# A gated-delta layer in tiles: state work over levels 0 to 3 of the next tile, preparation at levels 4 and 5

## What was changed

The two TensorE functions `values` and `outputs` are divided in two each, and their parts are placed one by one over levels 0 to 3 of the next tile. The preparation of the tile that follows is placed at levels 4 and 5. ScalarE's and VectorE's orders are changed to match. `pairs` on VectorE becomes `key_pairs` (before level 5) and `query_pairs` (after the scaling); `decayed_q` and `left_keys` follow there. One wait is new: `in_tile_values` of a tile's first chunk waits for `decayed_q` of the next tile. The operations and their sizes are the same as before.

```diff
 TensorE
-                def values(i, n):
+                def in_tile_values(i, n):
                     r = rows_of(i)[n]
                     pe.wait_ge(b_u, 2 * i + 2)
+                    if n == 0:
+                        pe.wait_ge(b_att, 2 * i + 3)
                     for h in range(HB_):
                         nc.tensor.matmul(both(0, P)[r, h, :], b_Uv[r, h, :], b_vt[r, i % 2, h, :], start=(h % 4 == 0), stop=False)
+
+                def state_values(i, n):
+                    r = rows_of(i)[n]
                     pe.wait_ge(b_wc, i + 1)
...
-                def outputs(i, n):
+                def state_outputs(i, n):
                     r = rows_of(i)[n]
                     if 2 * i + n >= 1:
                         pe.wait_ge(b_oc, 2 * i + n)
                     for h in range(HB_):
                         nc.tensor.matmul(misc[3][:, h * CHUNK:(h + 1) * CHUNK], b_S[:, h, :], b_eg[:, i % 2, h, r], start=(h == 0), stop=False)
+
+                def in_tile_outputs(i, n):
+                    r = rows_of(i)[n]
                     pe.wait_ge(b_kv, i + 1)
...
                 for i in range(QT + 1):
-                    for k in range(levels_of(i)):
-                        above(i, k)
-                        if i >= 1 and k == 0:
-                            values(i - 1, 0)
-                        elif i >= 1 and k == 1:
-                            outputs(i - 1, 0)
-                        elif i >= 1 and k == 2:
-                            outputs(i - 1, 1)
-                        elif k == 3:
-                            turn_v(i + 1)
-                        elif k == 4:
-                            decays(i + 1)
-                        if k >= 1:
-                            below(i, k)
-                        if i >= 1 and k == 1:
-                            values(i - 1, 1)
-                        elif k == 2:
-                            turn_k(i + 1)
-                        elif k == 3:
-                            products(i + 1)
+                    above(i, 0)
+                    if i >= 1:
+                        in_tile_values(i - 1, 0)
+                        state_values(i - 1, 0)
+                    above(i, 1)
+                    if i >= 1:
+                        state_outputs(i - 1, 0)
+                    below(i, 1)
+                    if i >= 1:
+                        in_tile_outputs(i - 1, 0)
+                    if i == QT:
+                        in_tile_values(i - 1, 1)
+                        state_values(i - 1, 1)
+                        old_weights(i)
+                        break
+                    above(i, 2)
+                    if i >= 1:
+                        in_tile_values(i - 1, 1)
+                    below(i, 2)
+                    if i >= 1:
+                        state_values(i - 1, 1)
+                    above(i, 3)
+                    if i >= 1:
+                        state_outputs(i - 1, 1)
+                    below(i, 3)
+                    if i >= 1:
+                        in_tile_outputs(i - 1, 1)
+                    above(i, 4)
+                    turn_k(i + 1)
+                    below(i, 4)
+                    turn_v(i + 1)
+                    above(i, 5)
+                    products(i + 1)
+                    below(i, 5)
+                    decays(i + 1)
                     old_weights(i)
-                outputs(QT - 1, 1)
+                state_outputs(QT - 1, 1)
+                in_tile_outputs(QT - 1, 1)
 ScalarE
                     copy_Z(i, 1)
                     if i >= 1:
                         copy_o(i - 1, 0)
+                    if i == QT:
                         copy_V(i - 1, 1)
-                    if i < QT:
-                        copy_Z(i, 2)
-                        if i >= 1:
-                            copy_o(i - 1, 1)
-                        copy_k(i + 1)
-                        copy_Z(i, 3)
-                        exp_pairs(i + 1)
-                        copy_v(i + 1)
-                        copy_Z(i, 4)
-                        exp_tokens(i + 1)
-                        copy_Z(i, 5)
+                        copy_w(i)
+                        break
+                    copy_Z(i, 2)
+                    if i >= 1:
+                        copy_V(i - 1, 1)
+                    copy_Z(i, 3)
+                    if i >= 1:
+                        copy_o(i - 1, 1)
+                    copy_Z(i, 4)
+                    copy_k(i + 1)
+                    exp_pairs(i + 1)
+                    copy_v(i + 1)
+                    copy_Z(i, 5)
+                    exp_tokens(i + 1)
                     copy_w(i)
 VectorE
                 for i in range(QT + 1):
                     first_level(i)
+                    level(i, 1)
                     if i >= 1:
                         new_state(i - 1, 0)
-                    level(i, 1)
-                    if i < QT:
-                        gate_rows(i + 1)
-                        if i >= 1:
-                            new_state(i - 1, 1)
-                        level(i, 2)
-                        log_pairs(i + 1)
-                        left_keys(i + 1)
-                        level(i, 3)
-                        pairs(i + 1)
-                        level(i, 4)
-                        decayed_q(i + 1)
-                        level(i, 5)
+                    if i == QT:
+                        scaled(i)
+                        break
+                    gate_rows(i + 1)
+                    level(i, 2)
+                    level(i, 3)
+                    if i >= 1:
+                        new_state(i - 1, 1)
+                    log_pairs(i + 1)
+                    level(i, 4)
+                    key_pairs(i + 1)
+                    level(i, 5)
                     scaled(i)
+                    query_pairs(i + 1)
+                    decayed_q(i + 1)
+                    left_keys(i + 1)
```

More of the change, by code:

```diff
@@ L2135, in left_keys, with key_pairs @@
                     nc.vector.tensor_tensor(b_kd[0:w, i % 2, :, :], b_kt[0:w, i % 2, :, :], per(b_kdf, i, P), ALU.mult).then_inc(b_kv, 1)
-                def pairs(i):
+                def key_pairs(i):
                     w, wd = width(i), span(i)
-                    e1, e2 = b_e1[0:w, i % 2, :, 0:wd], b_e2[0:w, i % 2, :, 0:wd]
+                    e1 = b_e1[0:w, i % 2, :, 0:wd]
                     dve.wait_ge(b_kk, 2 * i + 1)
@@ L2143, in pairs, with query_pairs @@
                     nc.vector.tensor_tensor(e1, e1, per(b_ba, i, wd), ALU.mult).then_inc(b_a, 1)
+                def query_pairs(i):
+                    w, wd = width(i), span(i)
+                    e2 = b_e2[0:w, i % 2, :, 0:wd]
                     dve.wait_ge(b_ex, 3 * i + 2)
@@ L2190, in dve @@
                 log_pairs(0)
+                key_pairs(0)
+                query_pairs(0)
+                decayed_q(0)
                 left_keys(0)
-                pairs(0)
-                decayed_q(0)
                 for i in range(QT + 1):
                     first_level(i)
+                    level(i, 1)
                     if i >= 1:
                         new_state(i - 1, 0)
-                    level(i, 1)
-                    if i < QT:
-                        gate_rows(i + 1)
-                        if i >= 1:
-                            new_state(i - 1, 1)
-                        level(i, 2)
-                        log_pairs(i + 1)
-                        left_keys(i + 1)
-                        level(i, 3)
-                        pairs(i + 1)
-                        level(i, 4)
-                        decayed_q(i + 1)
-                        level(i, 5)
+                    if i == QT:
[10 more added lines that the diff above has]
+                    level(i, 5)
                     scaled(i)
+                    query_pairs(i + 1)
+                    decayed_q(i + 1)
+                    left_keys(i + 1)
                 new_state(QT - 1, 1)
```

## The computation

```python
G = jnp.cumsum(g, axis=-1)
dec = jnp.exp(jnp.where(tri, G[..., :, None] - G[..., None, :], -jnp.inf))
kb = k * beta[..., None]
A = jnp.where(stri, jnp.einsum('bhncd,bhnsd->bhncs', kb, k) * dec, 0.0)
Tm = lax.linalg.triangular_solve(eye + A, jnp.broadcast_to(eye, A.shape), left_side=True, lower=True)
u = jnp.einsum('bhncs,bhnse->bhnce', Tm, v * beta[..., None])
w = jnp.einsum('bhncs,bhnsd->bhncd', Tm, kb * jnp.exp(G)[..., None])
attn = jnp.einsum('bhncd,bhnsd->bhncs', q, k) * dec
qe = q * jnp.exp(G)[..., None]
kd = k * jnp.exp(Gl - G)[..., None]          # Gl = G[..., -1:]

def step(S, xs):
    qe_i, u_i, w_i, attn_i, kd_i, dl_i = xs
    v_new = u_i - jnp.einsum('bhcd,bhde->bhce', w_i, S)
    o_i = jnp.einsum('bhcd,bhde->bhce', qe_i, S) + jnp.einsum('bhcs,bhse->bhce', attn_i, v_new)
    S = S * dl_i[..., None, None] + jnp.einsum('bhcd,bhce->bhde', kd_i, v_new)
    return S, o_i
```

## Baseline

| what | before |
|---|---|
| median of three runs | 3104.5 us |
| the profiled execution's own time | 3110.35 us |
| its span in the profile | 3108.5 us |
| mean granted TensorE clock | 0.943 |
| TensorE busy with matmuls, share of the span | 94% |
| VectorE, ScalarE, GpSimd busy | 46%, 30%, 20% |
| TensorE's share of the chain that ended last | 84% |

### One profiled run, no edit

How to read it: one execution, slowest core, us unless ns; L and a number is a source line. 1 busy time by engine, 2 the same in 40 slices (tenths; PEclk the granted TensorE clock), 3 DMA queues, 4 the chain that set the end, 5 groups by cost and what they waited for, 6 DMA issues and landing times.

```text
span 3108.5 us, 55325 instructions
## 1 busy us (share of the span) xinstructions
PE 2924.0 (94%) x24181; PEld 2800.0 (90%) x24181; DVE 1418.2 (46%) x1950; ACT 931.0 (30%) x1636; POOL 616.4 (20%) x518
## 2 busy tenths in 40 slices
PE   7998899999999899989999975999999988999998
PEld 6997599999999888879999975999999984999998
DVE  4554343344676434344344347343355543443432
ACT  5554222222233412122222222222235543322223
POOL 0001241122210111014122233122130011322213
PEclk9998899999999978669999986999999998999999
DMA  4236424333323000222333321334342345243333
GB/s 121 67 91 192 123 89 129 125 123 124 102 71 85 22 2 2 72 65 90 129 124 124 123 87 52 124 124 124 122 128 64 90 140 173 76 135 119 121 126 101
DMA packets 440936, 318.49 MB, mean 102 GB/s; under 512 B 17181, under 2 KB 427470, under 8 KB 438359
## 3 DMA queue, kind: packets, MB, share of 16 engines
q1 hardware_dynamic: 430967, 277.19, 29.5%
q0 software_dynamic: 9728, 37.75, 3.9%
HBM read 299.62 MB, written 71.68 MB: 119 GB/s over the span
## 4 chain that ended last, share of the span: by engine, by line
PE 84%; DVE 7%; ACT 3%; DMA 2%; issue 2%; SPq 1%; POOL 0%; ACTq 0%; DVEq 0%; POOLq 0%
PE acc L210 68%; PE misc L1667 1%; PE misc L1565 1%; PE misc L1678 1%; PE misc L887 1%; PE acc L1705 1%; PE acc L1698 1%; PE acc L1760 1%; ACT a_sw L1080 1%; PE misc L833 1%; ACT a_p L1036 1%; DMA s_kv<-cache_a_kv 1%; PE acc L1720 1%; PE misc L1682 1%; PE misc L1782 1%
## 5 line engine op out<-in xcount | busy, mean ns | idle before, releaser
L210 PE MATMUL acc<-act_hi,w_hi 128*128 128x272 f32 x3856 | 817.5, 293 | 21.7 <-DVE act_lo L260 13.8
L210 PE MATMUL acc<-act_hi,w_lo 128*128 128x272 f32 x3856 | 802.7, 290 | 0.0
L210 PE MATMUL acc<-act_lo,w_hi 128*128 128x272 f32 x3856 | 802.3, 289 | 0.0
L195 DVE TENSOR_TENSOR w_lo<-w_raw,w_hi 128x1024 fp32r<-128x1024 f32 (+1 forms) x367 | 583.3, 1589 | 314.2 <-ACT w_hi L188 312.8
L210 PEld LDWEIGHTS acc<-act_hi,w_hi 128*128 128x128 f32 x3856 | 608.1, 190 | 30.0 <-issue 18.9
L210 PEld LDWEIGHTS acc<-act_lo,w_hi 128*128 128x128 f32 x3856 | 609.8, 190 | 0.0
L210 PEld LDWEIGHTS acc<-act_hi,w_lo 128*128 128x128 f32 x3856 | 609.3, 190 | 0.0
L188 ACT ACTIVATE w_hi<-w_raw 128x1024 fp32r<-128x1024 f32 (+1 forms) x367 | 388.0, 1057 | 725.7 <-PE acc L210 663.6
L210 PE MATMUL acc<-h_hi,w_hi 128*128 128x272 f32 x2048 | 425.5, 289 | 0.0
L210 PE MATMUL acc<-h_lo,w_hi 128*128 128x272 f32 x2048 | 422.4, 287 | 0.0
L210 PE MATMUL acc<-h_hi,w_lo 128*128 128x272 f32 x2048 | 421.9, 287 | 0.0
(11 more groups left out here) (362 smaller groups left out, 2596.4 us busy)
## 6 DMA issues: line engine op xcount, KB each, us to landing
w_raw<-mlp_w SPq DMA_DIRECT2D x256, 512.0 KB, 3.9
new_a_kv_s<-cache_a_kv SPq DMA_DIRECT2D x128, 381.0 KB, 4.5
s_kv<-cache_a_kv POOLq DMA_DIRECT2D x40, 768.0 KB, 7.8
w_raw<-a_w_in SPq DMA_DIRECT2D x54, 512.0 KB, 4.1
w_raw<-b_w_in SPq DMA_DIRECT2D x32, 512.0 KB, 4.1
w_raw<-a_w_out SPq DMA_DIRECT2D x16, 576.0 KB, 4.0
s_kv<-cache_a_kv POOLq DMA_DIRECT2D x32, 192.0 KB, 5.0
new_a_kv_s<-cache_a_kv SPq DMA_DIRECT2D x16, 372.0 KB, 4.6
```

Of the source, the lines that this page charges most:

```text
L195: nc.vector.tensor_tensor(w_lo[:, t.slot, 0:t.kt, :], w_raw[:, t.raw, 0:t.kt, :], w_hi[:, t.slot, 0:t.kt, :].bitcast(F32), ALU.subtract).t ...
L210: last = nc.tensor.matmul(acc[:, t.first % 2, s, 0:HALF], w[:, t.slot, k, :], a[:, k, s * HALF:(s + 1) * HALF], start=(k == 0 and i == 0), ...
```

## Timing with the edit

Run time went down by 1.0%.

| what | before | after |
|---|---|---|
| median | 3104.68 us (4 runs) | 3072.78 us (4 runs, 3069.28 to 3084.16) |
| ratio to before, 95% interval | 1 | 0.9898, 0.9876 to 0.9919 |
| span of the profiled execution | 3108.5 us | 3082.4 us |
| mean granted TensorE clock in it | 0.943 | 0.948 |
| TensorE busy with matmuls | 2924.0 us | 2903.6 us |

The change made the kernel 31.9 us faster, 1.0%. Both profiled executions are longer than their medians: 3110.35 us before, and 3084.16 us after, where the other three show a clock of 0.955 to 0.956 and take 3069 to 3073 us. So the two traces differ by 26.1 us and not by 32; where the other 5 us went, no trace shows. The same number of matmuls is busy for 20 us less: they ran at a higher clock.

What follows compares the result with a forecast made beforehand. TensorE, not at its full rate, was taken to bound the delta layer's four state tiles. Gains of 9 (idle), 17 (half rate) and 4 (last piece) less 3 (tile 0) made 27 us: 3104.5 to about 3077, 8 in 10 between 3057 and 3097.

Steps and rivals of the forecast that it cites:

- The main cause: Three tiles with state work: 40 us in all is idle or half-rate time, with waits at a tile's end before half-rate products.
- The idle term: Three tiles with state work: moved preparation and divided state work cover the waits, removing most idle time, 9 us.
- The half-rate term: Same three tiles, packed more evenly: some 60 per cent of the half-rate time goes, 17 us.
- The last piece: Samples' tile after the state tiles, 38.79 us at clock 0.59: entered at a better clock, it may give 4 us.
- Tile 0: First tile, with no state work to fill levels 2 and 3: pays about 3 us.
- The way to the other side: Half rate persists, tile 0 costs 5 us, key products hold TensorE 2 to 3 us a tile: near 3115; slower 0.07.

## Afterwards

### Why the prediction came out as it did

The forecast was 27 us faster, 3077 us with a range of 3057 to 3097; measured were 3072.78 us, 31.9 us faster than 3104.68. The direction and the main cause were right. Of the four terms of the sum, the idle time (9 us) and the price of tile 0 (3 us) came out nearly as forecast, the half rate (17 us) was too small and the gain in the samples' tile (4 us) didn't come. That the sum of 27 us is so close to the 26.7 us by which the layer is shorter in the traces is luck: these last two errors, 5.9 us too little and 4.9 us too much, nearly cancel.

**The main cause: TensorE's clock in the tiles with state work.** The forecast read from the kernel before that three tiles of 54 to 58 us hold only 41 to 43 us of matmul at full rate, since their busy time ran at a mean clock of 0.76 to 0.85; short waits at each tile's end were taken to bring the half rate of the products behind them. For most of the loss that is what the runs showed. After the change the three tiles take 47.1, 45.5 and 43.4 us at clocks of 0.93, 0.96 and 0.98. Of the 31.4 us that they lost, 9.3 are idle time (11.4 to 2.1 us) and 22.9 are half rate (28.8 to 5.9 us of cost; both worked out from length, busy time and clock, with rounded clocks). Leaving the kernel before as it was and only putting 15 products of constants per tile into those waits gave 3082.28 us (ratio 0.9933): with the clock alone the three tiles lost 17.3 us, over half of the 31.4, and the cost of their half rate fell from 28.8 to 10.5 us. The rest fits the waits that now hold real work.

**Both parts of the change are needed.** With the preparation taken out of level 5 again and nothing else changed, the kernel took 3098.53 us (ratio 0.9995); idle time rose by 4.5 us and the cost of the half rate by 19.6 us. With the state work put back to levels 0 to 2, level 3 became the bare one and the kernel took 3093.24 us (ratio 0.998); filling the bare waits there with spare products brought it to 3083.78 us (0.9943). So the gain isn't in one of the moves. It is in leaving no level bare, that is, with nothing for TensorE between its dependent steps. In the kernel before, two waits of about 1.5 us and one of 0.7 us at a tile's end were followed by a half-rate stretch of 10 to 17 us; with level 3 bare, three such waits made a fall that had begun ahead of them last 13 and 20 us, where it lasted 6 to 7 us with the waits filled. The Trainium skill, "TensorE: Matmul & The Clock Gate", section "A second HAM failure mode: psum-queue depth-cycling", tells of a kernel whose frequent short idles between groups of products make the clock swing between its two levels; the waits of 0.7 to 1.5 us here, and the runs that filled them, agree.

**The idle term** (9 us) came out as forecast, 9.3 us.

**The half-rate term was too small.** It was put at 60 per cent of the loss, 17 us, a share that no row gave; 80 per cent, 22.9 us, came back. The first values of a tile went from 3.62 to 1.91 us, and most of what follows them runs at the full rate.

**The last piece failed.** The samples' tile, entered at a better clock, was to give 4 us. With the change it gave nothing: 39.67 us at a clock of 0.59, against 38.79 us at 0.59. It wasn't entered at a better clock, because the half rate begins ahead of it, at the end of tile 3, as TensorE's timeline of the kernel after shows:

```profile
1234.77 1.97 PE L1656 MATMUL acc<-b_tri,b_g 32*128 32x32 f32 x16
1236.67 2.86 PE L1691 MATMUL misc<-b_gt,b_kt 64*128 64x64 f32 x32
```

The old weights take 2.86 us where tiles 1 and 2 take 2.00. The size of the term was about right, its condition failed: in the kernel before with 15 products of constants per tile, the samples' tile was entered at the full rate and took 34.32 us, 4.5 less than the 38.79:

```profile
1245.69:1280.01 34.32, 32.08 (x225) 30.30 (x225) 6.80 (x27) 5.40 (x10) 0.19 (x1) 0.68 0.08 21
```

Ahead of the fall at the end of tile 3 stands the preparation of 32 sample tokens, whose decays work on 32 x 32 blocks. Whether the small blocks bring the fall stays open: in the kernel with the state work put back and spare products in its waits, the same decays are followed by old weights at the full rate (2.00 us), and the clock falls right behind those, in the samples' tile, which takes 39.18 us.

**Tile 0** was to pay 3 us and paid 3.8. Its levels 2 and 3 have no state work, as the forecast said, but part of the price has another cause: VectorE now does the left keys between the decayed queries and the first level. Before, it did them earlier, while the first level's mask was still to come. First lines of the kernel before, then of the kernel after:

```profile
1051.68 1.23 DVE L2135 TENSOR_TENSOR b_kd<-b_kt,b_kdf 128x1024 f32<-128x1024 f32 x1 [0.18 <-ACT b_kt L1895]
...
1060.33 1.15 PE L1667 MATMUL misc<-b_U,b_M 64*64 64x64 f32 x32 [1.70 <-DVE b_T L2159]
```

```profile
1062.45 2.28 DVE L2163 TENSOR_TENSOR b_kd<-b_kt,b_kdf 128x1024 f32<-128x1024 f32 x1
1064.65 0.67 DVE L2190 TENSOR_TENSOR b_U<-b_pack,misc 128x512 f32<-128x512 f32 x1
...
1066.07 1.97 PE L1667 MATMUL misc<-b_U,b_M 64*64 64x64 f32 x32 [3.43 <-DVE b_T L2191]
```

The first product of level 1 waits 3.43 us in place of 1.70, and starts at the half rate.

**The way to the other side didn't come about.** The key products ahead of level 5's correction on VectorE were feared to hold TensorE 2 to 3 us a tile. The wait ahead of the old weights is 0.35 us, and the decays cover the rest. The first level of the next tile, with query products, decayed queries and left keys ahead of it, makes TensorE wait for nothing in tiles 1 to 3: the whole idle time there is 0.81, 0.81 and 0.50 us. The new wait ahead of the first chunk's values, which is for the next tile's query products and not for its decayed queries, costs TensorE nothing there either.

**What stays open.** Some falls of the clock have no wait ahead of them. The kernel before has one in tile 1, at the end of the second chunk's outputs, where two groups of the same shape take 1.11 us and then 2.02:

```profile
1121.47 1.11 PE L1720 MATMUL acc<-w_raw,b_kd 64*128 64x128 f32 x8
1123.57 2.02 PE L1720 MATMUL acc<-w_raw,b_kd 64*128 64x128 f32 x8
```

It has another at that place in tile 3, and one late in tile 3, 3 us behind a wait of 0.35 us. By the lengths of its half-rate stretches, an estimate, some 20 of the 28.8 us stand behind the waits at the tiles' ends and some 8 in these falls; the forecast put all of it at the tiles' ends. The kernel after has one in tile 1 at the same place:

```profile
1129.46 1.11 PE L1728 MATMUL acc<-w_raw,b_kd 64*128 64x128 f32 x8
...
1131.25 1.52 PE L1728 MATMUL acc<-w_raw,b_kd 64*128 64x128 f32 x8
1132.69 1.97 PE L1667 MATMUL misc<-b_U,b_M 64*64 64x64 f32 x32
```

It cost about 3 us of tile 1 (46.28 x 0.07); tile 2 has a shorter one, tile 3 none but at its end. In the kernel with the state work put back and its waits filled, each tile kept one such fall at that place. These outputs multiply over 64 rows, where other products here have 128, but no run separated that from their place or length.

### What to carry to other kernels

Where a chain of dependent steps leaves TensorE waits of a microsecond, price them by the granted clock of the tile and not by the idle time: here 11 us of idle time stood beside 29 us of half rate, some 20 of them behind the waits. Spread the independent work so that every step of the chain has some behind it, since one bare level brings back most of the loss. To find out beforehand what such a change is worth, put products that nobody reads into the waits: if the kernel gets faster by doing more, the clock is the loss.

### What the runs showed of the hardware

TensorE's clock fell at the tiles' ends behind waits of 0.7 to 1.5 us, each ended by ScalarE or VectorE, in tiles where it was 93 per cent busy, though not behind every such wait: for 10 to 17 us the products that followed took 1.97 us for 1.15 and 3.62 us for 1.91. Products of constants in those waits kept the full rate behind them, with 15 a tile as with 30. And the clock also fell where TensorE had not waited for over 10 us, at the end of a chunk's outputs (1.11 us, then 1.87 us for two groups of the same shape), which the forecast didn't have. Such a fall lasted 6 to 7 us where work stood behind it, and 13 and 20 us where waits of 1.48, 0.69 and 1.48 us did.
